# Attention in a hybrid encoder layer: value products grouped by eight units, heads' outputs turned to token rows, output projection fed with token rows

## The chip, the core and the metric

The program runs on one core of one Trainium2 chip. The metric is the device time of one execution in microseconds (us), the median of several. TensorE (PE in the profile, PEld its weight loads) multiplies, VectorE (DVE) and ScalarE (ACT) work elementwise, GpSimd (POOL) prepares weights and biases, and SyncE (SP) issues nearly all DMAs. Everything is float32, or its float32r form, with values split into a high and a low part.

## The reference, cut to what matters

```python
h = rmsnorm(x, g_norm_mix); proj = h @ w_in           # q, k, v of both groups of heads
oa = neighbourhood_attention(qa, ka, va, na_rpb)      # 8 heads, 2-D window 8 x 16 on a 32 x 64 grid
ob = windowed_gqa_sink(qb, kb, vb, swa_sink)          # 8 heads, |q - k| <= 128, 2 key/value heads
#   each: p = softmax(q k^T * scale + bias or mask); o = p @ v
o = concatenate([rmsnorm(oa, g_out_na), rmsnorm(ob, g_out_swa)])
x = x + o @ w_out
x = x + (silu(h2 @ w_gate) * (h2 @ w_up)) @ w_down    # h2 = rmsnorm(x, g_norm_ffn)
return rmsnorm(x, g_final)
```

x has 2048 tokens of 1024 features, a head has 64 dimensions.

## The kernel before, in words

Four phases follow one another with barriers between them: the input projection (`project_phase`), the attention (`attention_phase`, L534), the output projection (`mix_phase`, L940) and the feed-forward part (`feed_phase`). The change touches the second and the third.

**Attention.** There are 8 rounds of two heads: rounds 0 to 3 are neighbourhood heads (near), 4 to 7 window heads (window). A round has 16 tiles of 128 queries, and each tile two heads, so it has 32 units u. A unit has a number of chunks of 128 keys: near tiles have 3, 4, 4, 3 chunks (by groups of four tiles, that is of eight units), window tiles have 3 (2 at both ends). The order of work is written out by hand in `stream` (L603): at step s an engine calls each of its stages for unit s - lag, in the order of its list. An engine works strictly in that order, so a stage that waits holds up all that is behind it.

- PE: `score` (L851, lag 0) makes the scores in one of 4 PSUM banks and waits until unit u - 4 was shifted. `turn` (L864, lag 5) transposes the probabilities, chunk by chunk, into one of 2 PSUM banks, after unit u - 2 was copied out. `values` (L876, lag 7) multiplies, once for each tile (every second unit), the chunks of both heads with V as 128x64 weights, the two heads in the two column halves of the array.
- DVE: `invert` (L815, lag 2) takes 1/total, `shift` (L786, lag 0) adds bias or mask to the scores and takes the minimum, `normalise` (L820, lag 2) multiplies the 128 x (chunks x 128) probabilities by 1/total, `results` (L828, lag 8) copies the outputs of eight units, which lie as head features x tokens, out of PSUM.
- ACT: `copy_turned` (L776, lag 5) copies the transposed probabilities to SBUF for every unit, `exp` (L768, lag 0) follows.
- SP: `advance` (L677) loads the next round's q, k and v by quarters of a round and stores the outputs into `o_scratch`, which has a row for each feature and a column for each token: 128 rows of 2 KB for eight units.
- POOL: makes the biases of the near rounds, and from the start of round 4 on scales and splits `w_out` for the next phase (L754 to L761).

In window rounds `shift` has an extra small copy of the sink value (L804) for units u < SN_BUFS, and waits for it.

**Output projection.** For 16 tiles of 128 tokens: `take_tile` loads the outputs (features on partitions), splits them into high and low (ACT L1051, DVE L1103), squares them and adds the squares with a DVE reduction (L1108) and two small PE products with ones (`stats`, L1181). `product` (L1199) makes four products of 12 matmuls with 512 columns for each tile. DVE adds each to x with the token's 1/rms as a factor (L1128). Then the row norm of the result is taken, it is transposed (`turn`, L1190) and stored for the feed-forward phase.

## Time and profile before

| what | value |
|---|---|
| median of 3 executions | 2333.44 us (2331.61 to 2334.02) |
| the profiled execution: own time, span of its trace | 2332.78 us, 2331.0 us |
| mean granted PE clock | 0.984 of full speed |
| PE busy over the span | 2223.8 us (95%) |
| DVE, ACT, POOL busy over the span | 1445.7, 922.2, 331.8 us (62, 40, 14%) |
| first score product, last output copy of the attention | start at 462.86, start at 820.94 us |
| stretch 523.0 to 566.5 us (one near round) | PE busy 43.50 of 43.50 us, DVE 39.68, ACT 37.27 |
| DMA engines in that stretch; DMA packets from 460 to 640 us | busy 0.99, 236 GB/s; 36037 |
| SP's waits for output copies before its stores (L674), 460 to 830 us | 159.3 us in 30 waits |
| output projection, its start: ACT splits the first tile; PE's first product | 829.47 us; 831.83 us |
| table load of ACT there (L1058) | 1.28 us |
| ACT square (L1054), DVE split (L1103), each 128x1024 | 1.05 us, 1.23 us |
| last transposition of 8 blocks after an idle time (L1196, at 1036.59 us) | 1.76 us |
| stretch 892.0 to 904.3 us (one tile) | PE busy 12.30 of 12.30 us, DVE 9.53 |
| first product of the feed-forward phase | 1050.86 us |

The span runs from the first to the last instruction, in one profiled execution; its own time is 1.8 us longer and 0.7 us under the median. A busy PE is read from the starts of its instructions: in the timeline they are pipelined, so the distance from one start to the next is what an instruction takes from PE, and start plus duration is when its result is there.

### The profile page before, as it was taken

How to read it: one execution, taken by the hardware profiler on the slowest of the kernel's cores; microseconds unless marked ns; L12 is line 12 of the kernel's file. 1: busy time of each engine (PE TensorE's matmuls, PEld its weight loads, DVE VectorE, ACT ScalarE, POOL GpSimd, SP SyncE). 2: the span in 40 equal slices, each digit the busy share in tenths (PEclk: the TensorE clock that was granted, in tenths of full speed). 3: DMA queues.
4: the chain of work that ended last, by engine and by line, in shares of the span. 5: the costliest groups of instructions: out<-in, count | busy, mean ns of one | idle time of the engine just before them, and what ended most of it. 6: DMA issues, size and time to landing. Idle time of an engine off the chain costs nothing.

```text
span 2331.0 us, 33582 instructions
## 1 busy us (share of the span) xinstructions
PE 2223.8 (95%) x11592; PEld 1832.8 (79%) x11592; DVE 1445.7 (62%) x2761; ACT 922.2 (40%) x1790; POOL 331.8 (14%) x308
## 2 busy tenths in 40 slices
PE   7999999699979989979999999999999999999998
PEld 5888888677857868857888888788888878788886
DVE  5411023289898857768666666856565667666676
ACT  4311122178858833325333333533333333232333
POOL 6301300244390000001111212000000001010100
PEclk9999999899999999989999999999999999999999
DMA  8534333599952145666454546532323276353544
GB/s 244 160 136 136 94 98 103 147 246 245 233 149 82 55 147 202 213 233 222 172 185 167 187 165 228 200 127 77 135 78 127 69 289 234 118 173 111 176 150 153
DMA packets 278071, 376.78 MB, mean 162 GB/s; under 512 B 15578, under 2 KB 184546, under 8 KB 273328
## 3 DMA queue, kind: packets, MB, share of 16 engines
q1 hardware_dynamic: 269920, 354.21, 47.7%
q0 software_dynamic: 5568, 11.87, 2.1%
q10 hardware_dynamic: 2448, 8.91, 1.3%
q8 instruction: 82, 1.34, 0.2%
q14 instruction: 53, 0.43, 0.1%
HBM read 237.84 MB, written 140.31 MB: 162 GB/s over the span
## 4 chain that ended last, share of the span: by engine, by line
PE 51%; DVE 2%; DMA 1%; issue 0%; ACT 0%; DVEq 0%; ACTq 0%
PE ff_psum L1842 12%; PE ff_psum L1843 12%; PE ff_psum L1844 12%; PE ff_psum L1876 6%; PE ff_psum L1878 5%; PE ff_psum L1877 5%; DVE ff_a L1671 1%; DMA ff_raw<-in_w_gate 0%; DVE ff_x L1769 0%; DVE ff_d L1665 0%; DMA ff_d<-down_scratch 0%; DVE ff_ring L1652 0%; DVE ff_h L1657 0%; DVE ff_x L1782 0%; ACT ff_d L1541 0%
## 5 line engine op out<-in xcount | busy, mean ns | idle before, releaser
L1842 PE MATMUL ff_psum<-ff_h,ff_ring 128*128 128x512 f32 x1232 | 480.9, 390 | 14.8 <-DVE ff_ring L1652 12.5
L1843 PE MATMUL ff_psum<-ff_h,ff_ring 128*128 128x512 f32 x1232 | 480.5, 390 | 0.0
L1844 PE MATMUL ff_psum<-ff_h,ff_ring 128*128 128x512 f32 x1232 | 480.3, 390 | 0.0
L1842 PEld LDWEIGHTS ff_psum<-ff_h,ff_ring 128*128 128x128 f32 x1232 | 231.9, 188 | 63.9 <-DVEq L1718 12.9
L1843 PEld LDWEIGHTS ff_psum<-ff_h,ff_ring 128*128 128x128 f32 x1232 | 232.1, 188 | 48.2
L1844 PEld LDWEIGHTS ff_psum<-ff_h,ff_ring 128*128 128x128 f32 x1232 | 231.9, 188 | 48.3
L1876 PE MATMUL ff_psum<-ff_d,ff_a 128*128 128x512 f32 x616 | 240.6, 391 | 8.2 <-DVE ff_x L1769 5.4
L1877 PE MATMUL ff_psum<-ff_d,ff_a 128*128 128x512 f32 x616 | 239.8, 389 | 0.0
L1878 PE MATMUL ff_psum<-ff_d,ff_a 128*128 128x512 f32 x616 | 239.7, 389 | 0.0
L1769 DVE TENSOR_TENSOR ff_x<-ff_psum,ff_x 128x512 f32<-128x512 f32 x224 | 153.8, 690 | 123.3 <-PE ff_psum L1878 123.0
L1652 DVE TENSOR_TENSOR ff_ring<-ff_raw,ff_ring 128x512 fp32r<-128x512 f32 x176 | 129.7, 739 | 106.0 <-ACT ff_ring L1532 106.0
L773 ACT ACTIVATE att_probs<-att_neg_scores,att_negmax 128x385 f32<-128x385 f32 (+3 forms) x256 | 163.3, 638 | 65.3 <-DVE att_negmax L812 62.7
L1652 DVE TENSOR_TENSOR ff_ring<-ff_sums,ff_ring 128x512 fp32r<-128x512 f32 x132 | 98.2, 745 | 118.9 <-ACT ff_ring L1532 118.5
L1532 ACT CAST ff_ring<-ff_raw 128x512 fp32r<-128x512 f32 x176 | 109.3, 622 | 150.4 <-PE ff_psum L1844 140.2
L1547 ACT CAST ff_a<-ff_a 128x768 fp32r<-128x768 f32 (+2 forms) x96 | 81.5, 877 | 210.3 <-DMA ff_a<-acts_scratch 210.3
L872 PE MATMUL att_turned<-att_ident,att_probs 128*128 128x128 f32 x816 | 134.7, 279 | 20.5 <-ACT att_probs_turned L780 10.0
L825 DVE TENSOR_SCALAR att_probs<-att_probs,att_rtotal 128x384 f32<-128x384 f32 (+2 forms) x256 | 149.4, 584 | 0.1
L1876 PEld LDWEIGHTS ff_psum<-ff_d,ff_a 128*128 128x128 f32 x616 | 115.6, 188 | 35.7 <-issue 4.3
L474 PE MATMUL proj_psum<-w_hi,hT_hi 128*128 128x512 f32 (+1 forms) x384 | 138.6, 361 | 1.6 <-DVE w_lo L372 1.6
L872 PEld LDWEIGHTS att_turned<-att_ident,att_probs 128*128 128x128 f32 x816 | 102.2, 143 | 47.6 <-DVE att_probs L825 21.4
L1500 POOL TENSOR_TENSOR ff_d<-ff_d 128x1536 fp32r<-128x1536 f32 x9 | 35.2, 3909 | 728.2 <-ACT ff_d L1541 728.2
L476 PE MATMUL proj_psum<-w_hi,hT_lo 128*128 128x512 f32 (+1 forms) x384 | 136.1, 354 | 0.0
(149 smaller groups left out, 4136.6 us busy)
## 6 DMA issues: line engine op xcount, KB each, us to landing
acts_scratch<-ff_acts SPq DMA_DIRECT2D x22, 1792.0 KB, 7.4
ff_a<-acts_scratch SPq DMA_DIRECT2D x24, 960.0 KB, 5.0
ff_raw<-in_w_gate SPq DMA_DIRECT2D x42, 512.0 KB, 3.8
ff_raw<-in_w_up SPq DMA_DIRECT2D x42, 512.0 KB, 4.0
att_q_stack<-qk_scratch SPq DMA_DIRECT2D x64, 256.0 KB, 5.2
ff_d<-down_scratch SPq DMA_DIRECT2D x21, 768.0 KB, 6.5
ffn_in_scratch<-mix_h_stage SPq DMA_DIRECT2D x8, 1792.0 KB, 6.2
ff_h<-ffn_in_scratch SPq DMA_DIRECT2D x14, 1024.0 KB, 8.4
```

The costliest lines, as they stand in the source:

```text
L474: pe.matmul(mm[:, m % 4, 0:w], hT_hi[:, k, toks], w_hi[:, k, 0:w], start=(k == 0), stop=False)
L773: nc.scalar.activation(pr[:, i, lo:hi], sn[:, i, lo:hi], ACT.Exp, bias=negmax[:, i:i + 1], scale=-1.0, accum_out=total[:, i:i + 1]).then_i ...
L825: nc.vector.tensor_scalar(pr[:, i, c0:c0 + n], pr[:, i, c0:c0 + n], rtotal[:, i:i + 1], None, ALU.mult).then_inc(probs_done, 1)
L872: last = pe.transpose(tp[:, u % 2, j * P:(j + 1) * P], pr[:, i, c0 + j * P:c0 + (j + 1) * P], ident[:])
L1652: nc.vector.tensor_tensor(ff.ring[:, m % TURNS, 1], weight_of(m), ff.ring[:, m % TURNS, 0], ALU.subtract) \
L1769: nc.vector.tensor_tensor(to, down_bank(e, j), to, ALU.add).then_inc(added, 1)
L1842: pe.matmul(out_bank, whi[:, k], hhi[:, :, k], start=(k == 0 and not onto), stop=False, skip_group_check=onto)
L1843: pe.matmul(out_bank, whi[:, k], hlo[:, :, k], start=False, stop=False, skip_group_check=onto)
L1844: last = pe.matmul(out_bank, wlo[:, k], hhi[:, :, k], start=False, stop=(k == 3), skip_group_check=onto)
L1876: pe.matmul(bank, hi, dhi, start=(i == 0 and not onto), stop=False, skip_group_check=onto)
L1877: pe.matmul(bank, hi, dlo, start=False, stop=False, skip_group_check=onto)
L1878: last = pe.matmul(bank, lo, dhi, start=False, stop=(i == n - 1), skip_group_check=onto)
```

## The change

It does the following in the attention:

- The probabilities are no longer multiplied by 1/total. They are transposed as they come from `exp`. `turn` now has lag 4.
- `values` has lag 5 and runs once for eight units (four tiles), 48 to 64 instructions in one run. The transposed probabilities have 16 buffers instead of 4, the probabilities 8, the shifted scores 4 instead of 8.
- Of eight units, `copy_turned` is done by DVE for 1, 4 and 6 and by ACT for the other five.
- The output of eight units is copied from PSUM by DVE (`columns`, lag 6), transposed back by PE in four blocks (`turn_back`, lag 7), and multiplied there with 1/total on the way to the stage (`normalise`, lag 8, with one reciprocal of 128x8).
- `o_scratch` has a row for each token. Eight units are stored in pieces of 512 bytes: near rounds with four DMAs for 128 rows each, window rounds with one.

In the output projection a tile arrives as token rows: ACT squares it with a sum in the same instruction, DVE multiplies it with 1/rms, PE transposes it (8 blocks, `o_turn`), ACT and DVE split it from PSUM. There are two products of 24 matmuls instead of four of 12, no `stats`, and DVE adds without a factor. PE's order for a tile is product 0, `o_turn` of the next tile, product 1, `turn` of the tile before.

The diff, cut to its core:

```diff
-    TURN_LAG, PV_LAG, NORM_LAG = 5, 7, 2
-    OUT_LAG = PV_LAG + 1
-    SC_BUFS, SN_BUFS, PT_BANKS, PT_BUFS, O_BANKS = 4, 8, 2, 4, 2
+    TURN_LAG, PV_LAG, OUT_LAG, BACK_LAG, NORM_LAG = 4, 5, 6, 7, 8
+    GROUP = 8
+    SC_BUFS, SN_BUFS, PR_BUFS, PT_BUFS = 4, 4, 8, 16
+    COPIED_BY_DVE = (1, 4, 6)
@@ SyncE
-            def store(r, b):
-                sp.wait_ge(o_copied, O_BANKS + 4 * r + b + 1)
-                sp.dma_start(o_dram[bass.ds(r * P, P), b * BANK:(b + 1) * BANK], o_st[:, b % 2, :]) \
-                    .then_inc(o_stored[b % 2], 16)
+            def store(kind, r, b):
+                sp.wait_ge(o_normed, 1 + 4 * r + b + 1)
+                rows = o_dram[b * BANK:(b + 1) * BANK, bass.ds(r * P, P)]
+                if kind.near:
+                    rows = rows.rearrange("(i t c) f -> i t c f", t=4, c=16)
+                    for t in range(4):
+                        sp.dma_start(rows[:, t], o_st[:, b % 2, t * P:(t + 1) * P]).then_inc(o_stored[b % 2], 16)
+                else:
+                    sp.dma_start(rows.rearrange("(t p) f -> p t f", p=P),
+                                 o_st[:, b % 2, :].rearrange("p (t f) -> p t f", t=4)).then_inc(o_stored[b % 2], 16)
@@ ScalarE
             def copy_turned(kind, r, u):
+                if by_dve(u):
+                    return
...
             stream(act, [(TURN_LAG, copy_turned), (0, exp)])
@@ VectorE
+            def copy_turned(kind, r, u):
+                if not by_dve(u):
+                    return
+                n = kind.chunks(u // 2) * P
+                dve.wait_ge(p_turned, PR_BUFS + UNITS * r + u + 1)
+                dve.wait_ge(pv_done, 4 * r + u // GROUP + 1)
+                nc.vector.tensor_copy(pt[:, u % PT_BUFS, 0:n], tp[:, u % 2, 0:n]).then_inc(copied_by_dve, 1)
+            def columns(kind, r, u):
+                if u % GROUP != GROUP - 1:
+                    return
+                b = u // GROUP
+                dve.wait_ge(pv_done, 2 + 4 * r + b + 1)
+                dve.wait_ge(o_turned, 4 * r + b + 1)
+                nc.vector.tensor_copy(o_cols[:, b % 2], op[:]).then_inc(o_copied, 1)
+            def normalise(kind, r, u):
+                if u % GROUP != GROUP - 1:
+                    return
...
+                nc.vector.reciprocal(rtotal[:], total[:, u - GROUP + 1:u + 1]).then_inc(inverted, 1)
+                dve.wait_ge(o_turned, 2 + 4 * r + b + 1)
+                dve.wait_ge(o_stored[b % 2], 16 + store_count(kind, r, b // 2))
+                dve.wait_ge(inverted, 4 + 4 * r + b + 1)
+                nc.vector.tensor_tensor(o_st[:, b % 2].rearrange("p (u d) -> p u d", d=HD),
+                                        ot[:].rearrange("p (u d) -> p u d", d=HD),
+                                        rtotal[:].rearrange("p (u a) -> p u a", a=1).broadcast_to([P, GROUP, HD]),
+                                        ALU.mult).then_inc(o_normed, 1)
-            stream(dve, [(NORM_LAG, invert), (0, shift), (NORM_LAG, normalise), (OUT_LAG, results)])
+            stream(dve, [(0, shift), (TURN_LAG, copy_turned), (OUT_LAG, columns), (NORM_LAG, normalise)])
@@ TensorE
-                pe.wait_ge(probs_done, UNITS * r + u + 1)
-                pe.wait_ge(pt_copied, UNITS * r + u + 1)
+                pe.wait_ge(exped, SN_BUFS + UNITS * r + u + 1)
+                wait_copied(pe, r, u - 2)
...
             def values(kind, r, u):
-                if u % 2 == 0:
+                if u % GROUP != GROUP - 1:
                     return
...
+                wait_copied(pe, r, u)
+                wait_copied(pe, r, u - 1)
+                pe.wait_ge(o_copied, 4 * r + b + 1)
+                for t in range(4 * b, 4 * b + 4):
...
+            def turn_back(kind, r, u):
+                if u % GROUP != GROUP - 1:
+                    return
+                b = u // GROUP
+                pe.wait_ge(o_copied, 1 + 4 * r + b + 1)
+                pe.wait_ge(o_normed, 4 * r + b + 1)
+                for t in range(4):
+                    last = pe.transpose(ot[:, t * P:(t + 1) * P], o_cols[:, b % 2, t * P:(t + 1) * P], ident[:])
+                last.then_inc(o_turned, 1)
-            stream(pe, [(0, score), (TURN_LAG, turn), (PV_LAG, values)])
+            stream(pe, [(0, score), (TURN_LAG, turn), (PV_LAG, values), (BACK_LAG, turn_back)])
@@ mix_phase
+            def o_turn(t):
+                pe.wait_ge(o_scaled, 2 * t + 2)
+                if t >= 1:
+                    pe.wait_ge(o_split_lo, t)
+                for k in range(KT):
+                    last = pe.transpose(otp[:, k], ot[:, t % 2, k // 4, k % 4 * P:(k % 4 + 1) * P], ident[:])
+                last.then_inc(o_turned, 1)
+            pe.wait_ge(ident_arrived, 16)
+            o_turn(0)
             for t in range(NT):
                 product(t, 0)
-                if t == 0:
-                    pe.wait_ge(const_in, 48)
-                    stats(0)
+                if t + 1 < NT:
+                    o_turn(t + 1)
                 product(t, 1)
                 if t >= 1:
                     turn(t - 1)
-                product(t, 2)
-                if t + 1 < NT:
-                    stats(t + 1)
-                product(t, 3)
             turn(NT - 1)
@@ mix_phase, ScalarE before the loop
+            o_squares(0)
+            o_root(0)
+            o_squares(1)
+            o_hi_part(0)
+            o_root(1)
```

## Rows read from the trace of the kernel before

**Rows 1.** Busy time of each engine in stretches: stretch and length; PE, PEld, DVE, ACT, POOL; PE clock.

```profile
650.00:658.00 8.00, 4.58 (x39) 2.85 (x35) 7.35 (x20) 3.44 (x10) 7.06 (x5) 1.00 1.03 253
658.00:666.00 8.00, 5.72 (x29) 4.16 (x31) 7.57 (x14) 3.19 (x10) 7.51 (x6) 0.50 0.30 76
674.00:682.00 8.00, 6.24 (x52) 4.37 (x51) 8.00 (x22) 5.41 (x16) 7.51 (x6) 1.00 0.44 125
...
714.00:752.00 38.00, 37.21 (x343) 29.93 (x341) 33.57 (x141) 32.46 (x98) 0.00 (x0) 1.00 0.26 83
```

**Rows 2.** Timeline of PE, three chunks a unit: start us, duration us, line, operation.

```profile
560.12 0.49 PE L872 MATMUL att_turned<-att_ident,att_probs 128*128 128x128 f32 x3
560.54 0.88 PE L890 MATMUL att_out<-att_probs_turned,att_values 128*64 128x128 f32 x12
561.35 0.45 PE L861 MATMUL att_scores<-att_k_stack,att_q_stack 128*128 128x384 f32 x1
561.63 0.34 PE L862 MATMUL att_scores<-att_k_stack,att_q_stack 128*128 128x384 f32 x1
561.81 0.49 PE L872 MATMUL att_turned<-att_ident,att_probs 128*128 128x128 f32 x3
562.06 0.43 PE L861 MATMUL att_scores<-att_k_stack,att_q_stack 128*128 128x384 f32 x1
```

**Rows 3.** Timeline of PE, four chunks a unit.

```profile
495.47 1.09 PE L890 MATMUL att_out<-att_probs_turned,att_values 128*64 128x128 f32 x16
496.50 0.50 PE L861 MATMUL att_scores<-att_k_stack,att_q_stack 128*128 128x512 f32 x1
...
497.08 0.60 PE L872 MATMUL att_turned<-att_ident,att_probs 128*128 128x128 f32 x4
497.43 0.48 PE L861 MATMUL att_scores<-att_k_stack,att_q_stack 128*128 128x512 f32 x1
```

**Rows 4.** Timeline of DVE: five of the 32 output copies, and one instruction behind.

```profile
565.34 0.69 DVE L839 COPY att_o_stage<-att_out 128x512 f32<-128x512 f32 x1
...
608.78 0.67 DVE L839 COPY att_o_stage<-att_out 128x512 f32<-128x512 f32 x1
...
642.65 0.68 DVE L839 COPY att_o_stage<-att_out 128x512 f32<-128x512 f32 x1
643.25 0.15 DVE L818 RECIPROCAL att_rtotal<-att_total 128x1 f32<-128x1 f32 x1
...
713.72 0.68 DVE L839 COPY att_o_stage<-att_out 128x512 f32<-128x512 f32 x1
...
751.61 0.68 DVE L839 COPY att_o_stage<-att_out 128x512 f32<-128x512 f32 x1
```

**Rows 5.** Timeline of DVE: one shift of a window unit and what follows.

```profile
708.91 0.62 DVE L812 CUSTOM_DVE_ANT_0 att_neg_scores<-att_scores,att_win_mask,att_neg_scores 128x384 f32<-128x384 f32 x1 [0.22 <-PE att_scores L862]
709.45 0.08 DVE L812 DVE_READ_ACCUMULATOR2_ANT att_negmax<- 128x1 f32 x1
```

**Rows 6.** Groups by form: the normalising multiply, 640 to 703 us and 714 to 790 us.

```profile
L825 DVE TENSOR_SCALAR att_probs<-att_probs,att_rtotal 128x384 f32<-128x384 f32 x33 | 34.5, 1044 | 0.0
...
L825 DVE TENSOR_SCALAR att_probs<-att_probs,att_rtotal 128x384 f32<-128x384 f32 x56 | 23.4, 419 | 0.0
```

**Rows 7.** Groups by form, ACT, 714 to 790 us: busy us, mean ns; idle before.

```profile
L773 ACT ACTIVATE att_probs<-att_neg_scores,att_negmax 128x385 f32<-128x385 f32 x57 | 35.2, 618 | 6.3 <-DVE att_negmax L812 6.3
...
L780 ACT COPY att_probs_turned<-att_turned 128x384 f32<-128x384 f32 x57 | 26.5, 464 | 3.1 <-PE att_turned L872 2.5
```

**Rows 8.** Timeline of PE in the output projection, one tile, its small parts.

```profile
900.12 1.04 PE L1196 MATMUL mix_turn<-mix_ident,mix_x_normed 128*128 128x128 f32 x8
900.91 0.47 PE L1207 MATMUL mix_mm<-w_pool,mix_o_hi 128*128 128x512 f32 x1
...
903.76 0.50 PE L1187 MATMUL mix_stat<-mix_ones,mix_squares_summed 128*128 128x2 f32 x4
904.12 0.49 PE L1207 MATMUL mix_mm<-w_pool,mix_o_hi 128*128 128x512 f32 x1
```

More of the change, by code:

```diff
@@ L627, in stream, with by_dve, wait_copied, store_count @@
             body(WIN, WIN, ROUNDS - 1, last=True)
+        def by_dve(u):
+            return u % GROUP in COPIED_BY_DVE
+        def wait_copied(eng, r, u):
+            if by_dve(u % UNITS):
+                done = sum(by_dve(v) for v in range(u % UNITS + 1))
+                eng.wait_ge(copied_by_dve, DVE_COPIES * (r + (1 if u >= 0 else 0)) + done)
+            else:
+                done = sum(not by_dve(v) for v in range(u % UNITS + 1))
+                eng.wait_ge(copied_by_act, ACT_COPIES * (r + (1 if u >= 0 else 0)) + done)
+        def store_count(kind, r, i):
+            return 64 * (2 * r + i) if kind.near else 16 * (2 * r + i) + 2 * (64 - 16) * NEAR_ROUNDS
         block = ctx.enter_context(nc.Block())
@@ L684, in advance @@
                         load_k(kind, r + 1, b)
-                        sp.wait_ge(pv_done, PT_BUFS // 2 + NT * r + 4 * (b + 1))
+                        sp.wait_ge(pv_done, 2 + 4 * r + b + 1)
                         load_v(kind, r + 1, b)
-                    store(r, b)
+                    store(now, r, b)
             load_q(NEAR, 0, 0)
@@ L876, in values @@
             def values(kind, r, u):
-                if u % 2 == 0:
+                if u % GROUP != GROUP - 1:
                     return
-                t = u // 2
-                b, n = t // 4, kind.chunks(t)
-                for i in kind.new_portions(t):
-                    pe.wait_ge(v_in[i], 16 * (r + 1) if kind.near else 16 * (NEAR_ROUNDS + 1))
-                pe.wait_ge(pt_copied, PT_BANKS + UNITS * r + u + 1)
-                if t % 4 == 0:
-                    pe.wait_ge(o_copied, 4 * r + b + 1)
@@ L886, in values @@
-                for j in range(n):
-                    v = v_sb[:, kind.value_chunk(t, j), :]
-                    for e in range(2):
-                        h = slice(e * HD, (e + 1) * HD)
-                        last = pe.matmul(op[h, b % 2, t % 4 * P:(t % 4 + 1) * P], v[:, h],
-                                         pt[:, (u - 1 + e) % PT_BUFS, j * P:(j + 1) * P],
-                                         start=(j == 0), stop=(j == n - 1))
-                last.then_inc(pv_done, 1)
-            pe.sem_inc(p_turned, SN_BUFS)
@@ L896, in _ @@
-            pe.sem_inc(pt_copied, PT_BANKS)
-            pe.sem_inc(pv_done, PT_BUFS // 2)
-            stream(pe, [(0, score), (TURN_LAG, turn), (PV_LAG, values)])
+                b = u // GROUP
+                for t in range(4 * b, 4 * b + 4):
+                    for i in kind.new_portions(t):
+                        pe.wait_ge(v_in[i], 16 * (r + 1) if kind.near else 16 * (NEAR_ROUNDS + 1))
+                wait_copied(pe, r, u)
+                wait_copied(pe, r, u - 1)
+                pe.wait_ge(o_copied, 4 * r + b + 1)
@@ new lines, in values @@
+                for t in range(4 * b, 4 * b + 4):
+                    n = kind.chunks(t)
+                    for j in range(n):
+                        v = v_sb[:, kind.value_chunk(t, j), :]
+                        for e in range(2):
+                            h = slice(e * HD, (e + 1) * HD)
+                            last = pe.matmul(op[h, t % 4 * P:(t % 4 + 1) * P], v[:, h],
+                                             pt[:, (2 * t + e) % PT_BUFS, j * P:(j + 1) * P],
+                                             start=(j == 0), stop=(j == n - 1))
@@ L1045, in _, with o_squares @@
         def _(act):
-            def take_tile(t):
+            def o_squares(t):
                 act.wait_ge(o_in[t % 2], 16 * (t // 2 + 1))
-                if t >= 2:
-                    act.wait_ge(mm_done, 4 * (t - 1))
-                nc.scalar.copy(o_hi[:, t % 2], ot[:, t % 2]).then_inc(o_split_hi, 1)
-                if t >= 1:
-                    act.wait_ge(sq_summed, t)
-                nc.scalar.activation(sq[:], ot[:, t % 2], ACT.Square).then_inc(o_squared, 1)
+                for g in range(2):
+                    if 2 * t + g >= 1:
+                        act.wait_ge(o_squared, 2 * t + g)
+                    nc.scalar.activation(sq[:], ot[:, t % 2, g], ACT.Square, accum_out=ossq[:, t, g:g + 1]) \
+                        .then_inc(o_squared, 1)
             def o_root(t):
@@ L1180, in _ @@
         def _(pe):
-            def stats(t):
-                pe.wait_ge(sq_summed, t + 1)
+            def o_turn(t):
+                pe.wait_ge(o_scaled, 2 * t + 2)
                 if t >= 1:
-                    pe.wait_ge(o_mean, t)
-                for g in range(2):
-                    last = pe.matmul(st[:, 2 * g:2 * g + 2], sqs[:, g, :], ones[:], start=True, stop=True)
-                last.then_inc(o_stat, 1)
+                    pe.wait_ge(o_split_lo, t)
+                for k in range(KT):
+                    last = pe.transpose(otp[:, k], ot[:, t % 2, k // 4, k % 4 * P:(k % 4 + 1) * P], ident[:])
+                last.then_inc(o_turned, 1)
             def turn(t):
```

213 lines of the change are left out of this document (99 added, 114 removed).

## The prediction

> **What bounds the kernel now.** I read the busy time by stretches first, then PE's timeline, then DVE's and ACT's for what a later order of work would wait for. In a near round PE is busy for all of the 43.5 us (table above), in a window round for 37.21 of 38.00 [rows 1]. PE's own steps add up to these times. With three chunks a unit, a score takes 0.45 from start to next start, three transposes 0.25, and twelve value instructions 0.81; between transposes and values there are 0.42 instead of 0.25, so entering a value run costs 0.17 [rows 2]. With four chunks a score takes 0.58, four transposes 0.35, sixteen value instructions 1.03 [rows 3]. From 12 to 16 instructions there are 0.22 more, so one costs 0.055, and 0.81 - 12 x 0.055 leaves 0.15 for leaving a run. Eight units with four runs are 8 x 0.70 + 4 x 0.98 = 9.5 us with three chunks and 8 x 0.93 + 4 x 1.20 = 12.2 with four. A near round has two groups of each: 43.4, and the copies of two rounds are 608.78 - 565.34 = 43.4 apart; a window round takes 751.61 - 713.72 = 37.9, or 9.5 a group [rows 4]. So PE sets the time, except in the first window round, where POOL works and DVE's multiply of 128x384 takes 1.044 us instead of 0.419 [rows 6]: from 642.65 to 713.72 [rows 4] are 71.1 us for five window groups and a last near one, 47.4 + 10 = 57.4 by the rates above, 13.7 too many. In the output projection PE is busy for the whole tile of 12.30 us too (table).
>
> **PE's work in the attention.** Three of four entries and exits go: 3 x 0.32 = 0.96 a group. Added are four transposes back, 0.35 [rows 3]. Eight units then need 8 x 0.70 + 48 x 0.055 + 0.32 + 0.35 = 8.9 us (before 9.5), and with four chunks 8 x 0.93 + 64 x 0.055 + 0.32 + 0.35 = 11.6 (12.2). That is -0.6 for each of 32 groups, if nothing waits.
>
> **What waits.** The new order has three places, which I walk through with units counted from the group's first, 0 to 7 being the values just run. A DVE operation on 512 columns from PSUM lasts 0.68 and its successor starts after 0.60 [rows 4]; for 384 I scale to 0.47, and the shift of 384 takes 0.54 in window rounds [rows 5]. A result is there 0.28 + 0.34 = 0.62 after a score's start [rows 2]; for each handover to another engine I take 0.1 (estimate).
> - *Transposing back.* Behind the value run PE does score 13, turn 9, score 14, turn 10 (1.40 us) and then `turn_back`, which needs `columns`. But DVE has that behind shift 13 and the copy of unit 9 in its list, and shift 13 needs score 13, which stands behind the value run: 0.72 + 0.54 + 0.47 + 0.68 + 0.1 = 2.5. PE stands still for 1.1. With four chunks: 0.84 + 0.60 + 0.60 + 0.68 + 0.1 = 2.8 against 1.86, so 0.95. Nothing hides this: all scores allowed by the four banks are out already.
> - *Turn 14.* It needs unit 12 copied, by DVE, behind shift 15, `normalise` and shift 16. From the start of `turn_back`: 0.35, score 15 0.72, shift 0.54, reciprocal and its own wait 0.3, multiply 0.60, shift 0.54, copy 0.47 and 0.2 until PE has it: 3.7. PE's own path (four scores, three turns) is 2.9: 0.8 lost. With four chunks 4.1 against 3.7: 0.4.
> - *The next value run.* It needs unit 15 copied by ACT, behind exp 17 and exp 18 (0.62 each [rows 7], shift 18 ends at 4.6 in the count above), then the copy, 0.46: 6.0, where PE would be ready at 5.5: 0.5 lost, both shapes.
>
> A window group so takes 8.9 + 1.1 + 0.8 + 0.5 = 11.3, +1.8. A near group of three chunks has two shifts of 0.47 in these chains: 11.0, +1.5; one of four 11.6 + 0.95 + 0.4 + 0.5 = 13.5, +1.3. The sixteen window groups give +29, the near rounds 4 x (2 x 1.5 + 2 x 1.3) = +22. DVE's sum is no bound: 8 x 0.54 + 3 x 0.47 + 0.6 + 0.9 = 7.2 of 11.3; ACT has 8 x 0.62 + 5 x 0.46 = 7.3. The sink copies in `shift` fall from eight to four a round, but now lie in these chains; I leave them at nothing.
>
> **The first window round** loses its excess: no multiply of SBUF by SBUF data is left, and the operations that read PSUM keep their length beside POOL (0.68 at 642.65 as at 713.72 [rows 4]). -13.7; the bounds are 0, if the new copies suffer as the multiply did, and -13.7.
>
> **The end of the attention** has a value run of 2.8, then columns, transposes and a multiply in series, where short runs and a copy stood: +1.5 (0 to +4).
>
> **Stores and SP.** Near groups are stored by four DMAs instead of one; SP waits 159 us in all for outputs (table), which covers the issues. The 512-byte pieces are 1536 more packets a near round beside about 9000 (36037 in four rounds), and the DMA engines are busy at 0.99 there. Lower bound nothing; upper, if packets set the rate, 17% on 43.4, so 50.8 us a round against the 49.0 of the walk: +7 in all. I take 0, as PE has no wait for a load in the steady near rounds. The output projection reads fewer, longer pieces: 0.
>
> **Output projection.** A tile gains `o_turn`, 0.79, and loses `stats`, 0.36 [rows 8]: +0.43, sixteen times +6.9; DVE gets less to do, so PE stays the bound. At the start the path from the loaded tile to the first product was 829.47 to 831.83, 2.4 us (table). Now: two squares 1.2, table load 1.28, root 0.3, two multiplies 0.9, eight transposes by a PE that stood idle 1.76, ACT split 1.0, DVE split 1.2, handovers: 7.8, so +5.4; no work covers it. At the end the turn of tile 14 and its copy stand before the last norm: +1.0. Sum +13.3.
>
> **Sum:** 29 + 22 - 13.7 + 1.5 + 13.3 = +52. The profiled execution took 2332.8, which gives 2385; the median of the runs is 0.7 higher, so 2385.6, and I say 2385.
>
> **Rivals.**
> - *The waits are covered* (faster). If DVE and ACT run ahead far enough for none of the three places to hold PE, each group gains 0.6: -19 - 13.7 + 1.5 + 13.3 = -18, so 2315. It decides at the first place: `columns` done within 1.4 us of the run's end. For it: before, PE waited for nearly nothing with the same operations. Against it: the order of the lists. 0.17.
> - *Only the first place holds PE* (the other chains being shorter than I count, for they hang on estimated handovers): per group -0.6 + 1.1 or + 0.95, 24 and 8 times, gives +15; + 1.1 = +16, so 2349. 0.17.
> - *The clock falls.* After 650 to 658 us, where PE was busy for 4.58 of 8.00, the granted clock was 0.50 in the next stretch, the 1.2 GHz level; with 6.24 of 8.00 it was 1.00 [rows 1]. The new group has PE at 8.9 of 11.3, near the second. A group at half clock takes 8.9 us more work, less the 2.4 of waits that it fills, +6.5; one group in five (as one of the six stretches of the first window round) makes +39, so 2424. 0.10. The Trainium skill says in "TensorE: Matmul & The Clock Gate", section "A second HAM failure mode: psum-queue depth-cycling", that short idle times between groups of matmuls can make the clock swing between its levels; by that rule this rival would be the likeliest and 2424 the time. The trace speaks for it in one stretch and against it in the others.
> - *The runs don't save the switches*, since each tile in a run starts a new accumulation: +0.96 x 32 = +31 on the forecast, within the clock's case. 0.04.
>
> **Numbers.** The forecast has 0.52, its own range is 2358 to 2410. From 2320 to 2412 leaves out most of the covered case and of the clock's. A measurement can tell 0.2%, 4.7 us, from no change: faster 0.18 (the covered case and part of the second), same 0.05, slower 0.77.
>
> **What would show it.** In the profile after: value runs of 48 and 64 instructions, 32 of them, at 0.055 each; a gap of about 1 us before every transposition back, put down to DVE's copy; gaps before turns 14 and before value runs; window groups 11.3 us apart; no DVE operation stretched in the first window round; 12.7 us a tile in the output projection and its first product some 7.8 us after the first tile. The prediction is wrong if PE is busy for over 95% of a window round, or if a group takes 9.5 us or less.

## The result and the profile after

The changed kernel takes 2403.0 us in the median (2401.1 to 2406.9, four runs) where the kernel before takes 2333.7 on the same chip: 1.030 of the time, 95% interval 1.0282 to 1.0318. The forecast was 2385 with a range of 2320 to 2412. The profiled execution took 2404.2 us, its span is 2402.1, and the mean granted clock 0.983.

By stages, from the two traces (us from the start of the span):

| | before | after | difference | forecast |
|---|---|---|---|---|
| last output of the attention is done | 821.6 | 860.0 | +38.4 | +39 |
| from there to the first product of the output projection | 10.2 | 15.6 | +5.4 | +5.4 |
| from there to the first product of the feed-forward phase | 219.0 | 245.5 | +26.5 | +7.9 |
| sum | | | +70.3 | +52 |

The span grew by 71.1. Nearly all of the error lies in the third row. In the second row two small errors cancel: the squares begin at 867.26 and the product at 875.61, 8.35 us instead of the 7.8 counted, and from the end of the attention to the squares it is 7.3 us where it was 7.9 to the split before.

**Attention.** Busy time by stretches, of the kernel after. Columns: stretch and length; PE, PEld, DVE, ACT, POOL; PE clock; share of the DMA engines, GB/s. First a near round, then the end of the first window round and the start of the second, then a steady window round.

```profile
530.00:579.00 49.00, 42.87 (x415) 35.64 (x414) 29.97 (x87) 30.90 (x85) 19.15 (x18) 1.00 0.87 207
700.00:750.00 50.00, 38.28 (x349) 32.02 (x348) 31.38 (x89) 27.37 (x82) 25.31 (x16) 0.93 0.32 85
750.00:796.00 46.00, 37.49 (x362) 31.25 (x361) 29.42 (x95) 28.84 (x86) 0.00 (x0) 1.00 0.24 68
```

PE was full or nearly full in such rounds before (43.50 of 43.50 us in a near round, 37.21 of 38.00 in a window round [rows 1]); now no engine is. In the window round PE is idle for 8.5 of 46 us, while DVE and ACT are idle for more than a third. So no engine's amount of work sets the time, but the order in which they wait for one another. Timeline of PE, kernel after, one window group (in brackets the idle time before and who ended it):

```profile
728.57 0.34 PE L904 MATMUL att_scores<-att_k_stack,att_q_stack 128*128 128x384 f32 x1
729.67 0.55 PE L914 MATMUL att_turned<-att_ident,att_probs 128*128 128x128 f32 x3 [0.76 <-DVE att_probs_turned L853]
...
731.21 0.55 PE L914 MATMUL att_turned<-att_ident,att_probs 128*128 128x128 f32 x3
732.07 2.62 PE L935 MATMUL att_out<-att_probs_turned,att_values 128*64 128x128 f32 x44 [0.30 <-ACT att_probs_turned L812]
734.62 0.45 PE L903 MATMUL att_scores<-att_k_stack,att_q_stack 128*128 128x384 f32 x1
...
735.77 0.49 PE L914 MATMUL att_turned<-att_ident,att_probs 128*128 128x128 f32 x3
737.17 0.66 PE L948 MATMUL att_out_turned<-att_ident,att_o_columns 128*128 128x128 f32 x4 [0.91 <-DVE att_o_columns L862]
737.58 0.42 PE L903 MATMUL att_scores<-att_k_stack,att_q_stack 128*128 128x384 f32 x1
```

And DVE beside it:

```profile
735.42 0.62 DVE L844 CUSTOM_DVE_ANT_0 att_neg_scores<-att_scores,att_win_mask,att_neg_scores 128x384 f32<-128x384 f32 x1 [3.19 <-issue]
735.96 0.55 DVE L853 COPY att_probs_turned<-att_turned 128x384 f32<-128x384 f32 x1
736.43 0.68 DVE L862 COPY att_o_columns<-att_out 128x512 f32<-128x512 f32 x1
737.03 0.61 DVE L844 CUSTOM_DVE_ANT_0 att_neg_scores<-att_scores,att_win_mask,att_neg_scores 128x384 f32<-128x384 f32 x1
738.36 0.62 DVE L844 CUSTOM_DVE_ANT_0 att_neg_scores<-att_scores,att_win_mask,att_neg_scores 128x384 f32<-128x384 f32 x1 [0.72 <-issue]
738.91 0.20 DVE L871 RECIPROCAL att_rtotal<-att_total 128x8 f32<-128x8 f32 x1
739.14 0.69 DVE L875 TENSOR_TENSOR att_o_stage<-att_out_turned,att_rtotal 128x512 f32<-128x512 f32 x1
```

The value run ends at 734.7. The output copy L862 could start then, but DVE stands idle until 735.42, 3.19 us in all, waiting for the score that PE could only make after the run, and it then does that shift and a copy first. So the output copy starts 1.7 us after its input was there, and PE stands still until it is done. All three gaps of the walk are there. Read from start to next start, less the rates of rows 2, PE loses 1.40 - 0.25 = 1.15 before `turn_back` (forecast 1.1), 1.10 - 0.18 = 0.92 before turn 14 (0.8) and 0.86 - 0.42 = 0.44 before the values (0.5).

**Output projection.** Four engines around one tile, kernel after. SP's queue first:

```profile
949.20 0.33 SPq L1060 DMA_DIRECT2D x_scratch<-mix_x_stage  x1
954.05 0.33 SPq L1056 DMA_DIRECT2D mix_x_stage<-in_x  x1
954.43 0.43 SPq L1049 DMA_DIRECT2D mix_o_rows<-o_scratch  x1
```

then ACT, DVE and PE:

```profile
958.77 0.63 ACT L1103 ACTIVATE mix_squares<-mix_o_rows 128x512 f32<-128x512 f32 x1 [1.78 <-DMA mix_o_rows<-o_scratch]
```

```profile
960.28 0.17 DVE L1162 TENSOR_SCALAR mix_o_mean<-mix_o_ssq 128x2 f32<-128x2 f32 x1 [6.85 <-ACT mix_squares L1103]
960.48 0.17 DVE L1164 RECIPROCAL mix_o_inv<-mix_o_mean 128x2 f32<-128x2 f32 x1
960.92 0.88 DVE L1167 TENSOR_SCALAR mix_o_rows<-mix_o_rows,mix_o_rms 128x512 f32<-128x512 f32 x2 [0.27 <-ACT mix_o_rms L1108]
```

```profile
961.86 1.09 PE L1236 MATMUL mix_o_turn<-mix_ident,mix_o_rows 128*128 128x128 f32 x8 [0.43 <-DVE mix_o_rows L1167]
```

The load of the outputs (L1049) is issued behind the load of x (L1056), and that behind the store of x for the tile before (L1060): it may overwrite the buffer only when that store has landed, 4.9 us after its issue. Then come the transfer, the squares, the root, the scaling, and only then `o_turn`. Before the change the load stood in the same place, but ACT and DVE had only to split the tile. Now a chain of 3.1 us stands between the tile's arrival and PE's `o_turn`, and the split comes behind that. The waits of the projection, 876 to 1122 us (us in total, times, longest):

```profile
ACT mix_squares L1103 <- DMA mix_o_rows<-o_scratch: 32.4, 12, 5.8
...
PE mix_o_turn L1236 <- DVE mix_o_rows L1167: 17.1, 7, 3.7
```

In the tiles without a wait the distance between two `o_turn` is 12.7 us, as forecast (12.30 and 0.4). Seven of the sixteen wait, up to 3.7 us, 17.1 in all: that is the missing 18.6 but for 1.5.

### The profile page after: what moved, and what is told of

Read it like the earlier page. It is cut to its first block, busy times and chain, and to the rows that moved or that the text cites. A ratio compares the mean times of both kernels' runs of the same rounds, so it can differ in the third digit from the quotient of the medians.

```text
span 2402.1 us, 33584 instructions
## 1 busy us (share of the span) xinstructions
PE 2228.7 (93%) x11784; PEld 1852.4 (77%) x11784; DVE 1337.0 (56%) x2377; ACT 889.6 (37%) x1742; POOL 322.6 (13%) x308
## 4 chain that ended last, share of the span: by engine, by line
PE 50%; DVE 2%; issue 0%; ACT 0%; DMA 0%; DVEq 0%; ACTq 0%
PE ff_psum L1887 11%; PE ff_psum L1889 11%; PE ff_psum L1888 11%; PE ff_psum L1921 5%; PE ff_psum L1923 5%; PE ff_psum L1922 5%; DVE ff_a L1716 1%; DVE ff_x L1814 0%; DVE ff_d L1710 0%; DMA ff_d<-down_scratch 0%; DVE ff_h L1702 0%; DVE ff_x L1827 0%; DVE ff_ring L1697 0%; ACT ff_d L1586 0%; ACT ff_h L1581 0%
## 5 line engine op out<-in xcount | busy, mean ns | idle before, releaser
L1887 PE MATMUL ff_psum<-ff_h,ff_ring 128*128 128x512 f32 x1232 | 480.5, 390 | 14.8 <-DVE ff_ring L1697 12.5
L475 PE MATMUL proj_psum<-w_lo,hT_hi 128*128 128x512 f32 (+1 forms) x384 | 135.8, 354 | 0.0
L903 PE MATMUL att_scores<-att_k_stack,att_q_stack 128*128 128x384 f32 (+2 forms) x256 | 113.8, 444 | 23.2 <-DMA att_k_stack<-qk_scratch 23.2
```

Of the source, the lines that this page charges most:

```text
L1887: pe.matmul(out_bank, whi[:, k], hhi[:, :, k], start=(k == 0 and not onto), stop=False, skip_group_check=onto)
```

## The experiments

**1. Each half alone.** In the first kernel the attention is the new one and `mix_phase` the old one, in the second the other way round:

```diff
-def mix_phase(...):   # of the kernel after
+def mix_phase(...):   # of the kernel before, reads o_scratch through a flat view
```

> The changed attention with the output projection of before; the projection reads the stored outputs in the wrong order (the same bytes under the old shape), so only its time is to be read. Theory (each part costs by itself what the two traces show for it): the attention grew from 821.6 to 860.0 us at its last output, so +38, 2372 us. Rival (the two parts act on one another, as by the barrier or by late stores): the sum of this and the next run's change is off from +69 by over 5 us.

> The attention of before with the changed output projection, which reads the stored outputs in the wrong order (the same bytes under the new shape). Theory: +5.4 at its start and +26.5 from its first product to the first product of the feed-forward part, so +32, 2365 us, and PE again waits some 17 us for the scaled rows of o. Rival (the recorded step: only PE's extra work of 0.43 us a tile, the start and the end count): +13, 2347 us; then the 17 us of waits came from late stores of the attention.

Measured: 2372.1 us with the new attention (1.0164, 1.0147 to 1.0181) and 2369.3 with the new projection (1.0146, 1.0129 to 1.0163). The halves add 37.4 and 34.6 us, together 72.0, where the whole change adds 69.3. So they are nearly independent. In the second kernel the projection takes 838.07 to 1086.81, 248.7 us, with the old attention ahead of it, and PE waits for `o_turn` seven times, 14.4 us in all (17 were expected): these waits are the projection's own and not a gift of the new attention. The measured 2369.3 is 4 us above the theory's 2365 and far from the rival's 2347.

**2. The projection's loads issued earlier.** The kernel after, with the loads of the outputs one place earlier in SP's list. The buffer of tile t + 3 is free once tile t + 1 is turned, in the middle of tile t's products, so its load can stand in front of the store of x and the load of x that held it up:

```diff
+            load_o(2)
             for t in range(NT):
-                if t + 2 < NT:
-                    load_o(t + 2)
+                if t + 3 < NT:
+                    load_o(t + 3)
```

> The changed kernel, with the loads of o tiles issued one tile earlier in SyncE's list, ahead of the store and load of x. Theory (a circle through SyncE's queue: scale, add, store of x1, load of x, load of o, squares, scale): the waits of PE for the scaled rows go, -17 us or a little more, 2385 us, tiles 12.7 us apart throughout. Rival (DVE or ACT is too late by itself in odd tiles, by the four sums): waits of 0.4 to 2 us a second tile stay, and under 8 us come back, over 2394 us.

Measured: 2389.5 us, 13.5 less (1.0231, 1.0214 to 1.0248), where 17 or a little more were expected. No `o_turn` waits any more, and the first 13 distances are 11.8 to 12.7 us; the last two are 14.7 and 14.1. In the profile the stage falls from 245.5 to 229.4. Waits of PE, 876 to 1105 us in this kernel:

```profile
PE ff_psum L1888 <- DVE ff_ring L1698: 12.5, 1, 12.5
PE mix_turn L1246 <- DVE mix_x_normed L1189: 9.3, 4, 5.2
```

The first is the wait at the start of the feed-forward phase, and it has this length before the change too. The second was 4.9 before the edit, so 4.4 of the 17.1 came back as another wait, for the row norm's result; that it had been hidden behind the stalled `o_turn` is likely but not shown. The edit changes nothing but when the outputs are loaded, and all waits of `o_turn` went: the place of the load in SP's queue was their cause. A slow DVE or ACT, the rival, is out.

**3. The output copy first in DVE's list.** The kernel after, with one entry moved:

```diff
-            stream(dve, [(0, shift), (TURN_LAG, copy_turned), (OUT_LAG, columns), (NORM_LAG, normalise)])
+            stream(dve, [(OUT_LAG, columns), (0, shift), (TURN_LAG, copy_turned), (NORM_LAG, normalise)])
```

> The changed kernel, with the copy of the output columns first in DVE's list of a step, ahead of the shift. Theory (the copy stands behind a shift whose scores stand behind the value run): the gap before each transposition back (0.8 to 1.0 us, 28 us in all) goes to nearly nothing, a window group takes 10.4 to 10.7 us instead of 11.4, and the kernel takes 22 to 28 us less, 2377 us. Rival (the next waits in the line, turn 14 behind DVE's copy and the value run behind ACT's, take up what the first gives back): a window group stays over 11.1 us and the kernel loses under 10 us.

Measured: 2372.4 us, 30.7 less (1.0149, 1.0128 to 1.0171; the four runs lie between 2363 and 2378). Timeline of PE in this kernel:

```profile
723.62 0.60 PE L948 MATMUL att_out_turned<-att_ident,att_o_columns 128*128 128x128 f32 x4
727.28 0.55 PE L914 MATMUL att_turned<-att_ident,att_probs 128*128 128x128 f32 x3 [0.55 <-DVE att_probs_turned L853]
729.59 2.84 PE L935 MATMUL att_out<-att_probs_turned,att_values 128*64 128x128 f32 x48 [0.22 <-ACT att_probs_turned L812]
```

The gap before `turn_back` (L948) is gone, the two others are still there and a little shorter. A window group takes 10.2 us instead of 11.4. The last output copy is at 822.35 instead of 857.88. In this profile, which is that of the slowest of the four runs, 9.6 us went the other way in the projection, whose stage took 255.1 instead of 245.5: PE waited 20.3 us for `o_turn` instead of 17.1, and the granted clock was 0.93, 0.97 and 0.93 in the three stretches of 50 us from 890 to 1040 us, where the changed kernel had 1.00 in each. The mean granted clocks of the four runs go with their times: 0.978 at 2377.9 us, 0.979 at 2372.7, 0.980 at 2372.0 and 0.983 at 2363.4. That the clock of this phase makes the difference is likely, but only one of them has a profile.

**4. The normalising later too.** As 3, with `NORM_LAG` 13 instead of 8, so that in DVE's list the multiply and its reciprocal stand behind the copy that turn 14 needs, and not in front of it.

> The run before (columns first) with the normalising multiply of DVE moved from lag 8 to lag 13, that is to the end of the list of the step in which the next value run starts, where DVE had 2.65 us idle. Theory (turn 14 waits for DVE's copy of unit 12 because the multiply of 0.9 us stands ahead of it): the gap of 0.55 us before turn 14 goes; then ACT's list (six exp, five copies) sets the start of the value run, so a window group takes 9.8 us instead of 10.2, near groups 0.2 to 0.4 less, and the kernel 8 to 13 us less than with columns first alone: about 2361 us. Rival (the copies by DVE are late for another reason, the shifts that wait for their scores): nothing changes, 2372 us.

Measured: 2373.0 us (1.0177, 1.0157 to 1.0197), no gain. The theory missed by 12 us, though its own step is right: the steady window groups take 9.5 us (expected 9.8). But in three near rounds the group between the first and the second output copy takes 14.1, 15.8 and 19.7 us where it was 12.3 in experiment 3, and one group of the first window round takes 14.8 instead of 10.2. Timeline of SP in this kernel, with the multiply of DVE that its first store waits for, then a row of PE:

```profile
515.07 0.69 DVE L875 TENSOR_TENSOR att_o_stage<-att_out_turned,att_rtotal 128x512 f32<-128x512 f32 x1
515.92 3.21 SPq L699 DMA_DIRECT2D o_scratch<-att_o_stage  x4
519.38 1.52 SPq L666 DMA_DIRECT2D att_q_stack<-qk_scratch  x2
521.08 3.00 SPq L676 DMA_DIRECT2D att_k_stack<-qk_scratch  x4
...
526.10 7.34 SPq L699 DMA_DIRECT2D o_scratch<-att_o_stage  x4
```

```profile
533.23 0.50 PE L903 MATMUL att_scores<-att_k_stack,att_q_stack 128*128 128x512 f32 x1 [2.08 <-DMA att_k_stack<-qk_scratch]
```

The store at 515.92 waits for the multiply, which is now later, and the loads of the next round's last quarter of q, k and v stand behind it in SP's list. The keys are issued from 521.08 to 524.08, and from its seventeenth unit on the new round needs them: its score waits until 533.23. So a step that the prediction put at nothing does cost, once the multiply is late and PE is fast enough to need the next loads.

**5. The runs undone.** The kernel after, with the values made tile by tile (12 instructions) and all else as it is; and the same edit on the kernel of experiment 4.

```diff
-                if u % GROUP != GROUP - 1:
+                if u % 2 == 0:
                     return
-                for t in range(4 * b, 4 * b + 4):
+                t = u // 2
```

> The changed kernel with the value products made tile by tile again (each at lag 5 after its second unit), all else as changed: four entries and exits a group instead of one. Theory (the long run withholds scores from DVE and ACT, and what it saves in switches is what they wait later): PE's own work grows by 0.96 us a group, the gap before the transposition back stays near 1 us, those before turn 14 and before the values go; a window group takes 10.9 to 11.2 us (11.4), and the kernel 0 to 12 us less, about 2397 us. Rival (switches are paid in full, the waits stay as they are): +31 us, 2434 us.

> Columns first and multiply late, and value products tile by tile. Theory: PE's own work is 8.9 + 0.96 = 9.9 us in a window group, with nothing waited for except now and then, so groups as long as with the long runs (ACT's 9.8 there), within 5 us of that kernel, about 2361 us. Rival (long runs are worth their switches once the waits are mended): 15 to 30 us slower than that kernel.

Measured: 2400.0 us (1.0286, 1.0269 to 1.0304) and 2400.1 (1.0283, 1.0266 to 1.0300). In the kernel after, undoing the runs costs nothing (3 us less, within the noise). In its profile a steady window group takes 10.4 to 10.95 us instead of 11.4, and the last output copy comes at 841.47 instead of 857.88; but the stage of the projection takes 252.9 instead of 245.5, with 20.5 us of waits for `o_turn`. In the kernel of experiment 4 the same edit costs 27 us: here the rival of that run held and not its theory. Of these 27, 18.3 lie in the attention (last copy at 841.90 instead of 823.58) and 8.2 in the projection, which was not edited; why its stage varies by some 8 us between such kernels stays open. A window group takes 10.4 us on average over a round instead of 9.5. The 0.9 are not switches alone, as PE's idle time grows too, from 2.0 to 3.2 us a round. What the long run saves is read directly in the kernel after:

```profile
691.99 2.84 PE L935 MATMUL att_out<-att_probs_turned,att_values 128*64 128x128 f32 x48 [0.23 <-ACT att_probs_turned L812]
694.76 0.45 PE L903 MATMUL att_scores<-att_k_stack,att_q_stack 128*128 128x384 f32 x1
```

48 value instructions take 2.77 us to the next start, against 4 x 0.81 = 3.24 for four runs of twelve [rows 2]; the prediction's rates give 48 x 0.055 + 0.15 = 2.79. The runs do save the switches; that rival is out. In the kernel after, what the long run saves is taken back by its waits.

**6. Both repairs.** Experiments 4 and 2 together.

> Columns first, multiply late and the loads of o one tile early, together. Theory (they act in different places): the savings add up, 14 us less than the kernel with the first two, 2347 us; still slower than before, as the output projection keeps some 16 us of longer start and extra transpositions. Rival (earlier groups bring the loads of the output projection or ACT into another wait): over 2353 us.

Measured: 2355.8 us (1.0096, 1.0079 to 1.0112), above the 2347 of the sum and beyond the 2353 from which the rival was to count: the late groups are still there (14.1, 15.4 and 20.5 us in near rounds, 18.0 in the first window round) and eat part of it. The projection takes 231.3 us.

**7. Stores a quarter of a round later.** As 6, but SP issues each group's store behind the loads of the next quarter instead of before them:

```diff
-                    store(now, r, b)
+                    if b:
+                        store(now, r, b - 1)
+                    elif before:
+                        store(before, r - 1, 3)
```

> The three edits together (columns first, multiply late, o loaded early), and SyncE issues the store of a group only after the loads behind the next group, so that the late multiply no longer holds up the next round's q, k and v. In the run with the three edits a group at the start of each near round took 14 to 20 us instead of 10 to 12, with PE waiting for k. Theory (SyncE's in-order list: the store waits for the late multiply, the loads stand behind it): these groups fall to 10.2 to 11.7 us, near rounds take 43 us, and the kernel 18 to 25 us less, about 2334 us, level with before. Rival (the near rounds move their 10.5 MB at the rate the DMA engines can, busy 0.97 to 0.99 in rounds of 45 us): near rounds stay above 44.5 us, and under 10 us are gained.

Measured: 2338.4 us (eleven runs; 1.0016, 1.0007 to 1.0025), 17.4 less where 18 to 25 were expected. The near rounds take 42.9 us (copies at 527.66 and 570.52), less than the 43.4 of before [rows 4]. SP in this kernel, to be held against experiment 4:

```profile
514.27 2.56 SPq L676 DMA_DIRECT2D att_k_stack<-qk_scratch  x4
...
517.89 7.97 SPq L699 DMA_DIRECT2D o_scratch<-att_o_stage  x4
```

The same keys are issued 6.8 us earlier, and from 500 to 660 us no score waits for keys. The long issue of the stores is still there (7.97 us here, 11.16 at 604.12) and by itself delays no group of this profile. So the order of SP's list caused the waits for keys that made experiment 4 miss. Whether it also caused the largest of the late groups there, that of 19.7 us, is less sure: PE's wait in it is put down to nothing, and experiment 8 shows such a group with the new list. One late group is left in this profile, at the start of the second window round. Timeline of DVE there:

```profile
682.95 1.67 DVE L843 COPY att_neg_scores<-att_sinks 128x2 f32 x1
684.83 0.62 DVE L851 CUSTOM_DVE_ANT_0 att_neg_scores<-att_scores,att_win_mask,att_neg_scores 128x384 f32<-128x384 f32 x1 [0.22 <-DVE att_neg_scores L843]
685.71 1.48 DVE L843 COPY att_neg_scores<-att_sinks 128x2 f32 x1
687.41 0.62 DVE L851 CUSTOM_DVE_ANT_0 att_neg_scores<-att_scores,att_win_mask,att_neg_scores 128x384 f32<-128x384 f32 x1 [0.22 <-DVE att_neg_scores L843]
```

A copy of two numbers for each partition takes up to 2.3 us beside POOL's work on `w_out`, and the shift waits for it. The kernel before had this already: four of its sink copies between 645 and 661 us took 0.93 to 1.02 us, all others 0.14 to 0.17. The changed kernel has the same: 1.40, 1.49 and 1.09 us from 711 us on, where the group takes 17.10 instead of 11.4.

**8. The sink copies by a reduction, and another share of copies.** As 7, with the copy replaced by a sum over one element; and, apart from it, as 7 with DVE taking the turned probabilities of units 1, 4, 7 instead of 1, 4, 6.

```diff
-                        nc.vector.tensor_copy(sn[:, i, 0:W:W - 1],
-                                              sinks[...].broadcast_to([P, 2])) \
-                            .then_inc(sink_set, 1)
+                        nc.vector.tensor_reduce(sn[:, i, 0:W:W - 1],
+                                                sinks[...].broadcast_to([P, 2])
+                                                .rearrange("p (a b) -> p a b", b=1),
+                                                mybir.AxisListType.X, ALU.add).then_inc(sink_set, 1)
```

> The version with the four edits (columns first, multiply late, o loaded early, stores behind the loads), with the two-column sink copies of DVE made by a reduction over one element instead of a copy. Theory (a copy from SBUF to SBUF waits for POOL's operation on w_out, as the multiply did before; 0.16 us became 0.8 to 2.3 us at the first units of the first two window rounds): these operations stay under 0.25 us, the group of 14.75 us at the start of the second window round goes to 10 us, and the kernel takes 5 to 8 us less than 2338, about 2332, no different from before. Rival (the reduction is held up as well, or the group is long for another cause, as loads): the group stays over 13 us and the time 2338.

> The same, with units 1, 4 and 7 of eight copied by DVE instead of 1, 4 and 6. Theory (the value run starts 0.2 to 0.3 us late for ACT's copy of the eighth unit, behind two exps): a window group takes 9.3 us instead of 9.5 and the kernel 3 to 6 us less than the one before it in this list. Rival (turn 16 or DVE's own copy becomes the late one): the same time or up to 5 us more.

Measured: 2332.9 us with the reduction (eleven runs; 0.9996, 0.9987 to 1.0005) and 2338.0 with the other share (1.0018, 1.0008 to 1.0027). The groups of the DVE form list from 640 to 720 us, kernel with the reduction (busy us, mean ns):

```profile
L843 DVE TENSOR_REDUCE att_neg_scores<-att_sinks 128x2 f32<-128x2 f32 x4 | 0.6, 150 | 0.2 <-DVE att_sinks L839 0.2
L843 DVE TENSOR_REDUCE att_neg_scores<-att_sinks 128x2 f32 x4 | 0.6, 149 | 0.0
```

0.15 us each beside the same work of POOL, and no steady group of the window rounds is above 9.6 any more. It is level with the kernel before, not ahead of it. The other share brought three of four steady groups to 9.3 to 9.4 us, as its theory had it, and the fourth to 9.7, and gained no time, as its rival had it: its profile has a group of 19.5 us at 632 us. The kernel with the reduction has one of 17.4 there, where experiment 7 had 11.8. SP and PE in it:

```profile
606.64 13.41 SPq L699 DMA_DIRECT2D o_scratch<-att_o_stage  x4
```

```profile
620.36 0.77 PE L911 MATMUL att_scores<-att_k_stack,att_q_stack 128*128 128x512 f32 x1 [3.92 <-issue]
```

SP needs 13.4 us to issue the four stores of a group at the end of the near rounds, and PE, idle for 3.92 us for nothing that the profile names, goes on at 620.36, 0.3 us after SP is through. Whether PE waits there for a load that the stores slow down was not tried and stays open.

**9. Long rows for the stores.** The kernel after, with each group stored as 128 rows of 2 KB by one DMA.

```diff
-                    for t in range(4):
-                        sp.dma_start(rows[:, t], o_st[:, b % 2, t * P:(t + 1) * P]).then_inc(o_stored[b % 2], 16)
+                sp.dma_start(rows[bass.ds(r * P, P), b * BANK:(b + 1) * BANK], o_st[:, b % 2, :]) \
+                    .then_inc(o_stored[b % 2], 16)
```

> The changed kernel with outputs stored as before, one DMA of 128 rows of 2 KB a group, into the same bytes under the old shape, so that the projection reads them in the wrong order: only its time is to be read. Theory (the recorded step: the 512-byte pieces are off PE's path): 2403 us, within 3 us. Rival (the pieces, or SyncE's 3 to 7 us to issue four such DMAs, hold up loads): 5 to 9 us less.

Measured: 2405.3 us (1.0306, 1.0290 to 1.0322), no change. In the kernel as it was changed neither the packets nor the four issues cost, though a store now takes SP 0.37 us to issue and not 3.2. Long rows were not tried in the faster kernels; what cost there was a store's place in front of loads (experiments 4 and 7).

## Why the prediction was right, and where it was not

The direction, the mechanism in the attention and the range held. By its own steps:

- **PE's work and the three waits: right.** Window groups take 11.39 us (725.03 to 850.27 in eleven), forecast 11.3; a steady near round takes 49.4, forecast 49.0. Experiment 3 removes the first wait and little else, and a group gets 1.2 us shorter where 1.1 was counted. Experiment 4 takes away the second from most groups, and a group gets 0.7 shorter (0.8 counted). With both gone it takes 9.5: the 8.9 counted for PE's work and the third wait.
- **The first window round: the step was miscounted, and came out near by luck.** The output copies of before, 642.65 and 713.72 [rows 4], are five groups apart and not six, as five intervals between copies of the list of 32 show. Without contention they take 48 and not 57.4 us; experiment 8 measures it: 641.90 to 690.39, 48.5 us, beside the same POOL work. So before, 23 us were lost there and not 13.7. After, the same five groups take 660.81 to 725.03, 64.2 us, where five of 11.4 are 57.0: 7.2 are still lost. 5.7 of them lie in the last group, that of 17.10 us, beside three sink copies of 1.1 to 1.5 us, which the step had left at nothing, and a stretch near the 1.2 GHz level (below). That the sink copies make such a group late is shown in experiment 8 (14.75 us with them, 9.50 without). The net, -15.9, is near the -13.7 taken; two errors nearly cancel. That the multiply of 1.044 us [rows 6] made up the 23 was not tried by itself, and so is argued only.
- **End of the attention: +1.5 forecast.** From the last but one output copy to the end of the last output it is 9.7 us after and 4.8 before, +4.9. At the other end the first copy comes 2.5 us earlier (486.81 and 489.28), since its lag is shorter. Together +2.4, and the sum of the stage is +38.4 for +39.
- **Stores and SP in the attention: nothing, right for this kernel** (experiment 9), and wrong as soon as the multiply is late and PE faster (experiments 4 and 7).
- **Output projection, start: +5.4 as forecast**, by luck in part: the path counted as 7.8 us took 8.35, and the load in front of it 0.6 less.
- **Output projection, steady: the step that failed.** "DVE gets less to do, so PE stays the bound" looked at sums of busy time. PE's own share was right, 12.7 us a tile. But the outputs of a tile must now be squared, rooted and scaled before PE can turn them, and their load stands in SP's list behind a load that waits for a store. This chain is longer than the time that the loads have ahead; it costs 17.1 us of waits, and experiment 2 removes them by issuing the loads one tile earlier. The stage then takes 229.4 us; with the forecast +7.9 it would be 226.9. The prediction had walked the lists of PE, DVE and ACT in the attention, and not SP's list here. The measured 2403 lies 18 above the forecast and inside the range, up to 2412, because the other terms, two of them by errors that cancel, came out near their size.
- **The clock's rival: out.** The granted clock stayed at 1.00, the 2.4 GHz level, over 46 us with some four groups of three gaps of 0.3 to 0.9 us. In one place of the window rounds it fell, PE's timeline after:

```profile
717.92 0.69 PE L914 MATMUL att_turned<-att_ident,att_probs 128*128 128x128 f32 x2 [2.83 <-DVE att_probs_turned L853]
718.66 4.77 PE L935 MATMUL att_out<-att_probs_turned,att_values 128*64 128x128 f32 x44
```

PE had been busy for 2.94 of the 8.00 us from 710 to 718, the last of its idle times there being 2.83 us long. From 718.66 to 723.40 the granted clock was 0.53, near the 1.2 GHz level, and 44 value instructions took 4.77 us instead of 2.62. The section "A second HAM failure mode: psum-queue depth-cycling" in "TensorE: Matmul & The Clock Gate" of the Trainium skill tells of a kernel in which frequent short idle times of PE between groups of matmuls made the clock swing between its levels. In this trace the short gaps of every window group did not.

- **Waits covered, and only the first place: out**, since all three gaps are in the profile at about the forecast size.

What is left of the change in its best version (experiment 8, 2332.9 us): the attention's last output is done at 805.4 us instead of 821.6, 16 us earlier. The projection starts 5.2 later relative to it, and takes 229.8 instead of 219.0. That is 16 us again: in this profile the attention is faster than before, and what the projection pays for taking token rows is just as much.

## What to carry to other kernels

In this kernel a long run of one engine's instructions saved its switches and starved the others for its length; before grouping, write down for the first thing needed after the run what stands ahead of it in each list, and put that thing first. Do the walk for SP's list too, at both ends of every buffer: here a load behind a store that waited for a result turned into a wait of PE elsewhere, twice. Count groups by numbering the rows of a view, and not from the names of the phases between them.

## What the hardware showed that was not expected

- A copy of 128x2 numbers within SBUF took 0.16 us alone and up to 2.32 beside POOL's work on 128x1024; a reduction of the same data beside the same work took 0.15. The copies from PSUM beside it kept their 0.68.
- Four DMAs of 128 rows of 512 bytes took SP 3.2 us to issue in most groups of the near rounds, up to 10.8 in some (experiment 4) and once 13.4 (the last near round, experiment 8), while four loads of the keys mostly took 2.5 to 3.0. They cost nothing measurable in the changed kernel (experiment 9), where one such issue takes 10.0.
- PE's waits are longer than the idle time shown beside them: 0.76 us idle before turn 14 are 0.92 from start to start, since the last instruction before a gap is shown with its whole duration and costs PE less in a full pipeline. The three gaps are 1.97 us by idle time and 2.51 by starts.
